# Two transposes per unit moved from TensorE to DMA in an eight-core gated encoder

### What is the reference?

```python
h = rms_norm(x, norm_g) * (1 + scale) + shift
u, v, z_a, q, f, i, z_b, g_a, g_b = split(h @ w_in)
y_a = gelu(u) * (tril(W_s) @ LN(gelu(v)) + b_s) * silu(z_a)           # branch A
k = (1 - lb) * sigmoid(-f)                                            # branch B, per head
S_t = diag(f_t) S_(t-1) + k_t i_t^T ;  o_t = S_t^T silu(q_t)
y_b = rms_norm_head(o) * gnorm_g * silu(z_b)
m = sigmoid(g_a) * (y_a @ w_pa) + sigmoid(g_b) * (y_b @ w_pb)
x = x + gate * (m @ w_o)
```

### Which lines change?

The decayed k of each head goes from kd to kdT by one DMA transpose (128 x 512 bf16) that ScalarE issues; each half block of y goes from szb to ybT by another, eight of either kind in a prompt unit. VectorE's copy of k is gone, and its multiplication by the norm weight now works from SBUF to SBUF, in place. GpSimd's fifth decayed head waits for the first four k transfers to land.

```diff
-    def kt(h):                                   # TensorE
-        e.wait_ge(t_kd.sem, t_kd.at(u, (h + 1) * (1 if q["p"] else 2)))
-        pt = bank(("kt", u, h), t_kt, t_kt.at(u, h + 1))[:, :].bitcast(BF16)
-        for tb in range(4):
-            ins = e.transpose(pt[:, tb * 128:(tb + 1) * 128], kd[:, h % 4, tb * 128:(tb + 1) * 128], identb[:])
-        closes(("kt", u, h), ins)
...
-    if h >= 4: kt(h - 4)                         # after q group h
...
-                        e.wait_ge(t_kt.sem, t_kt.at(u, 4 * hf + 4))
+                        e.wait_ge(t_kt[hf].sem, t_kt[hf].at(u, 4))
...
-    def yT(h):                                   # TensorE, bank, NB transposes of szb
...
-    if i < 4: kt(4 + i)
...
-    if n in (NS + 2, NS + 3) and i % 2 == 0:
-        for h in range(4): yT(4 * (n - NS - 2) + h)
...
+    def kd_tokens(h):                            # ScalarE
+        e.wait_ge(t_kd.sem, t_kd.at(u, (h + 1) * (1 if q["p"] else 2)))
+        e.dma_start(out=kdT[:, :, h * 128:(h + 1) * 128], in_=kd[:, h % 4, :], transpose=True).then_inc(t_kt[h // 4].sem, 16)
+    def y_feat(k):
+        b, hf = k // 2, k % 2
+        e.wait_ge(t_yb.sem, t_yb.at(u, k + 1))
+        e.dma_start(out=ybT[:, 4 * hf:4 * hf + 4, b * 128:(b + 1) * 128], in_=szb[:, b, hf * 512:(hf + 1) * 512], transpose=True).then_inc(t_yd.sem, 16)
...
+    if s >= 7: kd_tokens(s - 7)                  # f stage, steps 7 and 8
...
+    if h in (0, 1, 6, 7): kd_tokens({0: 2, 1: 3, 6: 4, 7: 5}[h])     # after q group h
...
+    if i < 2: kd_tokens(6 + i)
...
+    for n in range(NS):
+        if i == max(4 + 2 * NS, 12 + 2 * n):
+            if n == 0: e.wait_ge(full, nfull[("U", u, NS - 1, 0 if q["p"] else 1)])
+            y_feat(n)
...
-    def k_tokens(h):                             # VectorE
-        e.tensor_copy(out=kdT[:, :, h * 128:(h + 1) * 128], in_=blocks(pbank[...])).then_inc(t_kt.sem, 1)
...
-    def y_feat(h):
-        e.tensor_scalar(out=ybT[:, h, :T], in0=pbank[where[("yT", u, h)]]..., scalar1=pv[:, l, 32 + h:33 + h], op0=ALU.mult)
+    def y_gain(h):
+        e.tensor_scalar(out=ybT[:, h, :T], in0=ybT[:, h, :T], scalar1=pv[:, l, 32 + h:33 + h], scalar2=None, op0=ALU.mult).then_inc(t_yT.sem, 1)
...
+    if i in (len(dense) - 3, len(dense) - 2):
+        e.wait_ge(t_yd.sem, t_yd.at(u + 1, 0))
+        for h in range(4): y_gain(4 * (i - len(dense) + 3) + h)
...
     def decayed(h):                              # GpSimd
         if h >= 4:
-            e.wait_ge(full, nfull[("kt", u, h - 4)])
+            e.wait_ge(t_kt[0].sem, t_kt[0].at(u, 4))
```

More of the change, by code:

```diff
@@ L228, in build_nc @@
         t_xn = tick("x_normed", 8); t_w = tick("ln_k", 8); t_sc = tick("scan", 8)
-        t_ext = tick("ends", 8); t_rel = tick("rel", 8); t_qx = tick("q_rel", 16, 8); t_kt = tick("kd_tok", 8)
+        t_ext = tick("ends", 8); t_rel = tick("rel", 8); t_qx = tick("q_rel", 16, 8)
         t_bn = tick("bn", 12, 6); t_vn = tick("v_normed", 4); t_vo = tick("v_affine", 0, 4); t_at = tick("A_masked", 32, 16)
@@ L243, in build_nc @@
         d_bo = sem("d_bsp_out"); d_bs = tick("d_bsp", 1, step=16); d_sp = [sem("d_sp0"), sem("d_sp1")]
+        t_kt = [tick(f"d_kd_tok{i}", 4, step=16) for i in range(2)]; t_yd = tick("d_y_feat", 8, 4, step=16)
         d_s0 = sem("d_s0"); d_so = sem("d_so"); d_bc = sem("d_bc"); d_vo = sem("d_vo")
@@ L413, in pe_prog @@
                         ada_block(B_Q + h // 4)
-                    if h >= 4:
-                        kt(h - 4)
                 if u == 0:
@@ L478, in outputs @@
                     closes(("o", u, k), ins)
-                def yT(h):
[L482 to L486, removed]
                 for i, (kind, k) in enumerate(dense_order(NB)):
@@ L522, in pe_prog @@
                             ada_block((B_U if kind == "u" else B_ZA) + k // 4)
-                    if i < 4:
-                        kt(4 + i)
                     n = (i - 4) // 2
@@ L529, in pe_prog @@
                         outputs(n - 1)
-                    if n in (NS + 2, NS + 3) and i % 2 == 0:
-                        for h in range(4):
-                            yT(4 * (n - NS - 2) + h)
                 def merge_gates(dc):
@@ L639, in act_prog @@
                             e.activation(out=qx[:, h, 0:NB, 0:128], in_=blocks(C(r)[:, :T]), func=AF.Exp, scale=-1.0).then_inc(t_Eq.sem, 1)
+                    if s >= 7:
+                        kd_tokens(s - 7)
                     for k in i_after(NB, s):
@@ L649, in act_prog @@
                     e.activation(out=xn[:, h % 2, :T], in_=pbank[where[("q", u, h)]][:, :T], func=AF.Silu)._wait_ge(full, nfull[("q", u, h)]).then_inc(t_q.sem, 1)
+                    if h in (0, 1, 6, 7):
+                        kd_tokens({0: 2, 1: 3, 6: 4, 7: 5}[h])
                 def state_bf16(k):
@@ L690, in act_prog @@
                         e.activation(out=E(k % 2)[:, :T], in_=pbank[where[("za", u, k)]][:, :T], func=AF.Silu)._wait_ge(full, nfull[("za", u, k)]).then_inc(t_z.sem, 1)
+                    if i < 2:
+                        kd_tokens(6 + i)
                     n = (i - 3) // 2
@@ L693, in act_prog @@
                         state_bf16(n)
+                    for n in range(NS):
+                        if i == max(4 + 2 * NS, 12 + 2 * n):
+                            if n == 0:
+                                e.wait_ge(full, nfull[("U", u, NS - 1, 0 if q["p"] else 1)])
+                            y_feat(n)
                     n = (i - 6) // 2
@@ L808, in dve_prog @@
                         e.tensor_copy(out=WTs[:, v, :], in_=xT[1][:, v, :])._wait_ge(t_su.sem, 4).then_inc(t_dc.sem, 1)
-                def k_tokens(h):
-                    e.tensor_copy(out=kdT[:, :, h * 128:(h + 1) * 128], in_=blocks(pbank[where[("kt", u, h)]][:, :].bitcast(BF16)[:, :512]))._wait_ge(full, nfull[("kt", u, h)]).then_inc(t_kt.sem, 1)
                 for h in range(8):
@@ L823, in dve_prog @@
                         ada_in(0)
-                    if h >= 4:
-                        k_tokens(h - 4)
                 if u == 0:
@@ L862, in head_gate @@
                     e.tensor_tensor(out=szb[:, b, hf * 512:(hf + 1) * 512], in0=pbank[where[("o", u, k)]][:, :], in1=xn[:, k % 2, :], op=ALU.mult).then_inc(t_yb.sem, 1)
-                def y_feat(h):
-                    e.tensor_scalar(out=ybT[:, h, :T], in0=pbank[where[("yT", u, h)]][:, :].bitcast(BF16)[:, :T], scalar1=pv[:, l, 32 + h:33 + h], scalar2=None, op0=ALU.mult)._wait_ge(full, nfull[("yT", u, h)]).then_inc(t_yT.sem, 1)
+                def y_gain(h):
+                    e.tensor_scalar(out=ybT[:, h, :T], in0=ybT[:, h, :T], scalar1=pv[:, l, 32 + h:33 + h], scalar2=None, op0=ALU.mult).then_inc(t_yT.sem, 1)
                 dense = dense_order(NB)
@@ L892, in dve_prog @@
                         ada_in([("zb", NB - 1), ("zb", 2 * NB - 1), ("v", 2 * NB - 1), ("u", 7), ("za", 7)].index(dense[i]) + 1)
-                    if i < 4:
-                        k_tokens(4 + i)
                     n = (i - 8) // 2
@@ L901, in dve_prog @@
                         next_state(n)
-                    if i % 2 == 0 and n in (NS + 2, NS + 3):
+                    if i in (len(dense) - 3, len(dense) - 2):
+                        e.wait_ge(t_yd.sem, t_yd.at(u + 1, 0))
                         for h in range(4):
-                            y_feat(4 * (n - NS - 2) + h)
+                            y_gain(4 * (i - len(dense) + 3) + h)
                     if d >= 2 * NB + 8:
```

### What does the profiler show before the change?

The page is one execution under the profiler, slowest core; times in us unless marked ns, Lnnn a source line. Parts: engine busy times, 40 slices in busy tenths (PEclk is TensorE's granted clock), DMA queues, the critical chain, the costliest instruction groups (busy, mean ns, idle before and its releaser), DMA issues.

```text
span 3481.6 us, 58077 instructions; the slowest of 8 cores (3462.5 to 3481.6 us)
## 1 busy us (share of the span) xinstructions
PE 3180.5 (91%) x18738; PEld 1613.0 (46%) x19070; DVE 2109.6 (61%) x3969; ACT 1587.0 (46%) x3898; POOL 1521.4 (44%) x1708
## 2 busy tenths in 40 slices
PE   4898898989899999899899999898999999898876
PEld 1444444444454545354444545353545444354645
DVE  4536557475666657484757566584847475664655
ACT  3424445263444545273535454452636263543362
POOL 5343525454552515443643535354534434543232
PEclk9899999999999999999999999999999999999888
DMA  9899888987754364444344343353443433345665
GB/s 186 196 190 200 188 174 171 196 198 195 199 185 173 128 176 158 151 172 157 139 162 152 126 159 122 128 181 139 173 150 135 148 141 134 139 164 195 226 221 182
DMA packets 90898, 583.90 MB, mean 168 GB/s; under 512 B 9456, under 2 KB 20080, under 8 KB 25456
## 3 DMA queue, kind: packets, MB, share of 16 engines
q1 hardware_dynamic: 75920, 471.11, 38.1%
q0 software_dynamic: 14688, 109.06, 19.0%
HBM read 606.35 MB, written 78.64 MB: 197 GB/s over the span
## 4 chain that ended last, share of the span: by engine, by line
PE 59%; DVE 10%; DMA 8%; POOL 8%; ACT 7%; issue 6%; SPq 1%; POOLq 0%; DVEq 0%; ACTq 0%
PE pb L360 46%; PE pb L367 9%; DMA sb_wb<-wall 5%; POOL sb_xa L975 3%; POOL sb_xa L973 3%; DVE sb_st L874 2%; DVE sb_S L857 1%; DMA wsc<-sb_wb 1%; ACT sb_h L595 1%; DMA sb_wb<-wsc 1%; DMA sb_gu<-wall 1%; DVE sb_vtok L883 1%; PE pb L333 1%; ACT sb_Zb L666 1%; ACT sb_fr L700 1%
## 5 line engine op out<-in xcount | busy, mean ns | idle before, releaser
L360 PE MATMUL pb<-sb_h,sb_wb 128*128 128x512 bf16 (+1 forms) x6745 | 1512.9, 373 | 104.1 <-DMA sb_wb<-wall 29.2
L360 PEld LDWEIGHTS pb<-sb_h,sb_wb 128*128 128x128 bf16 x6912 | 673.5, 99 | 824.3 <-issue 160.9
L367 PE MATMUL pb<-sb_wb,sb_h 128*128 128x512 bf16 x3162 | 756.8, 384 | 44.9 <-DMA sb_wb<-wall 26.7
L922 DVE SCALAR_TENSOR_TENSOR sb_fr<-sb_fr,pb 128x512 f32<-128x512 f32 (+1 forms) x288 | 189.5, 658 | 645.6 <-PE pb L360 645.6
L367 PEld LDWEIGHTS pb<-sb_wb,sb_h 128*128 128x128 bf16 x3264 | 314.2, 99 | 389.5 <-issue 60.0
L709 ACT ACTIVATE sb_fr<-pb 128x512 f32<-128x512 f32 (+1 forms) x288 | 165.1, 573 | 701.8 <-PE pb L360 595.1
L1044 POOL TENSOR_TENSOR sb_fr<-sb_fr 128x512 f32<-128x512 f32 (+1 forms) x144 | 173.8, 1209 | 587.9 <-DVE sb_fr L796 587.6
L973 POOL TENSOR_TENSOR sb_xa<-sb_x 128x512 f32<-128x512 f32 (+1 forms) x216 | 232.4, 1081 | 382.2 <-DVE sb_x L935 354.8
L360 PE MATMUL pb<-sb_gu,sb_wb 128*128 128x512 bf16 (+1 forms) x1138 | 257.7, 367 | 0.7
L360 PE MATMUL pb<-sb_kdT,sb_wb 128*128 128x512 bf16 (+1 forms) x1120 | 256.6, 367 | 1.7
L975 POOL TENSOR_TENSOR sb_xa<-sb_xa 128x512 f32<-128x512 f32 (+1 forms) x189 | 242.9, 1285 | 14.8
(11 more groups left out here) (148 smaller groups left out, 4579.7 us busy)
## 6 DMA issues: line engine op xcount, KB each, us to landing
sb_wb<-wsc SPq DMA_DIRECT2D x344, 1024.0 KB, 5.7
sb_wb<-wall POOLq DMA_DIRECT2D x94, 1024.0 KB, 14.5
wsc<-sb_wb SPq DMA_DIRECT2D x48, 1024.0 KB, 9.4
yp<-sb_x SPq DMA_DIRECT2D x8, 2048.0 KB, 7.3
sb_x<-xp SPq DMA_DIRECT2D x7, 2048.0 KB, 12.7
sb_Bsp<-bspd SPq DMA_DIRECT2D x18, 512.0 KB, 7.8
sb_x<-xp POOLq DMA_DIRECT2D x1, 2048.0 KB, 11.0
sb_x<-spw POOLq DMA_DIRECT2D x1, 2048.0 KB, 63.6
```

The costliest lines, as they stand in the source:

```text
L360: ins = e.matmul(p_[:, :T], lhsT=w_[:, kc, j * 128:(j + 1) * 128], rhs=src[:, kc, :T], start=kc == 0, stop=kc == 7)
L367: ins = e.matmul(p_[:, :], lhsT=h_[:, kc, tb * 128:(tb + 1) * 128], rhs=w_[:, kc, :], start=kc == 0, stop=kc == 7)
L922: e.scalar_tensor_tensor(out=gate[k % 4][:, :T], in0=gate[k % 4][:, :T], scalar=1.0, in1=pbank[where[("pm", u, k)]][:, :T], op0=ALU.add, o ...
```

### How fast was the old version?

| | |
|---|---|
| time, median of 3 runs (lowest to highest) | 3543.55 us (3486.61 to 3611.79) |
| the profiled execution: time, span | 3483.14 us, 3481.6 us |
| TensorE busy in the span | 3180.5 us (91%), 18738 matmuls |
| VectorE, ScalarE, GpSimd busy | 2109.6 (61%), 1587.0 (46%), 1521.4 us (44%) |
| DMA, mean | 168 GB/s, 90898 packets |
| chain that ended last | PE 59%, DVE 10%, DMA 8%, POOL 8%, ACT 7%, issue 6% |

### Faster or slower?

Change in run time: +6.1%.

The changed kernel is slower: 1.061 times the kernel before, 95% interval 1.051 to 1.071. The median of four runs is 3801.20 us (3716.07 to 4084.91) against 3523.85 us (3486.61 to 3611.79) for the kernel before; the profiled execution took 3716.07 us, its slowest core 3714.5 us. In some executions one die of the chip, four of its eight cores, shows a lower granted clock and longer spans; ratios here are taken from executions or dies without that, and four such executions of the changed kernel took 3685.01 to 3718.92 us.

The account below looks back on a forecast made before the run. TensorE's stream was taken to set the pace: about 63 us saved by removing its transposes, about 65 us returned as stalls behind ScalarE's DMA issues, so near nothing. Expected 3560 us, range 3450 to 3800 us.

Parts of the forecast that it names:

- near nothing, with the risk on the slow side: Whole kernel: about 63 us saved on TensorE against about 65 us given back; chance 0.43 for slower by over 2%.
- What is removed, 3.6 us a unit of TensorE's stream, all on the path: TensorE's k and y transposes: 3.6 us saved per prompt unit, 2.7 us per sample unit, about 63 us, 1.8%.
- An issue holds ScalarE 1.2 us: ScalarE's DMA issues: each estimated at 1.2 us, about two activations, without a row that prices one.
- The stall stands at the first q groups, 3 to 4 us a unit: Four k issues at the first q groups: some 5 us lateness, 3 to 4 us TensorE stall per unit, about 65 us.
- The five y issues in a row meet a TensorE several banks ahead: ScalarE's five consecutive y issues: TensorE can run several PSUM banks ahead there; no cost was given.
- 128 KB should land in time, except in the first quarter: DMA transposes: 128 KB lands in time, except in the first quarter, where DMA engines are already 90% busy.
- The strongest way to a slower kernel: Issues holding ScalarE 2.5 us or more, or transfers landing late: 10 us per unit, ending near 3700 us.

### Why was the prediction right on the risk and wrong on the sum?

The forecast was 3560 us, 16 us above the 3543.55 us known of the kernel before, "near nothing, with the risk on the slow side", in a range of 3450 to 3800 us. The kernel took 1.061 of the time before. Of 3523.85 us that is 3739 us, high in the range; the plain median of the four runs, 3801.20 us, is 1 us above it. What was right is the risk and its side; the sum was not.

The main cause of the slower kernel is that TensorE's pace was made to hang on small DMA transposes in the first four units, where the weight casts (GpSimd's DMA queue converting the weights to bf16) and their stores keep the DMA engines about 90% busy. Those units took 971 us in place of 837 us. With them alone put back on TensorE they took 837 us again, and the kernel 1.021 of the time before in place of 1.059 (both by the spans of cores 4 to 7). Units 4 to 6, which still have a few casts, lost another 37 us (567 to 604 us). The second cause is five y issues in a row on ScalarE: with the same issues spread behind its squares, units 7 to 15, which have no casts, took 1697 us in place of 1735 us, and less than the 1718 us of the kernel before. All these are sums over the units, the mean of cores 4 to 7, timed from the first group of f to the next unit's.

- **What is removed, 3.6 us a unit of TensorE's stream, all on the path: right where no casts run.** With all transposes issued from SyncE, so that ScalarE was free, units 7 to 15 took 1688 us against 1718 us before, 3.3 us a unit: 1.8 us from the first za group to the first gate, where y's transposes had stood, and 1.7 us from the first q group to the first u group, where k's had stood, less 0.2 us elsewhere. In units 4 to 6 nothing was saved (572 against 567 us).
- **An issue holds ScalarE 1.2 us: right where the DMA engines have room.** The least was 1.19 us and the median 1.26 us over the whole kernel. A plain copy from the same place held it 0.60 us.
- **The stall stands at the first q groups, 3 to 4 us a unit, because four k issues meet full PSUM banks there: too large.** From the first q group to the first u group units 7 to 15 took 389 us with k issued by ScalarE, 377 us with everything issued by SyncE and 393 us before. The k issues of ScalarE so cost 1.3 us a unit there, less than the 1.7 us that they save.
- **The five y issues in a row meet a TensorE several banks ahead: the step that failed for the later units.** The banks were counted, but not who frees them. One bank, that of the last output block, waits for ScalarE's squares, then GpSimd, then VectorE. The five issues stand ahead of those squares and held ScalarE 9.06 us in unit 6; VectorE stood idle 11.97 us and TensorE stopped 4.40 us. The stretch from the first u group to the first za group became 4.1 us a unit longer in units 7 to 15 (195 against 157 us), and with the issues spread 3.3 us of it came back (165 us). This term had been put at nothing. With it the later units add up: 3.5 us saved, 1.3 and 4.1 us lost, 1.9 us a unit slower (1735 against 1718 us).
- **128 KB should land in time, except in the first quarter: the exception was named and given no price, and it is the largest term.** In the changed kernel's trace the median landing of k there was 12.8 us, against 5.4 us later, single issues held ScalarE up to 17.31 us, and the units lost 134 us. The landing times of large plain transfers (5.7 us for 1 MB) were the ground; a transpose of 128 KB took as long as that in the later units (5.4 us).
- **The strongest way to a slower kernel, 10 us a unit and near 3700 us, by issues of 2.5 us or more or by late landings: it met the total, and the mechanism in part.** The profiled execution took 3716 us. In the first four units both of its conditions held (an issue held ScalarE 2.9 us in the mean, and landings were late), at 33 us a unit and not 10. In units 7 to 15 neither did (issues of 1.2 us by the median, landings of about 5 us), and the loss was 1.9 us a unit. That the mean of all units comes to 11.5 us, near the 10 named, is luck. A kernel slower by over 2% was given 0.43, less than no change with 0.47; with a transfer that no row prices, on an engine that frees PSUM in order, it should have been the likeliest case.

Two things stay open. How the 134 us of units 0 to 3 divide between ScalarE standing at the issue and data that lands late: with SyncE issuing, 953 of 971 us remain, but the stretches in which they are lost are others, and SyncE's own standing also delays the weights (TensorE waited 100.7 us for cast weights on core 5, against 66.6 us). In the changed kernel TensorE waited on that core, from 60 to 1080 us, 45.6 us for k to land, 25.3 us for banks that ScalarE itself had to empty (zb) and 50.4 us for the bank behind the squares and VectorE's gating; the kernel before waited nothing for the first two and 9.2 us for the third. Shown is that both come with transposes in the units that have casts and that neither the issuing engine nor the spacing cures them. And the 14 to 29 us that the two sample units lose whenever k goes by DMA transpose (298 us before), and not when k alone is put back on TensorE (297 us) or copied plainly (298 us): why was not tried, and in one run single cores lie 40 us apart there.

### What carries over to other kernels?

A DMA issue is an instruction of the engine that issues it, and it can hold that engine long (1.19 us at best here, 17.31 us at worst); count it in that engine's order, and look which long chain (here squares, rstd, gating, PSUM bank) stands behind it. Before work moves from a busy engine to DMA, look at the DMA's busy tenths at that place of the kernel, not at its mean: the same edit, issued from SyncE, gained 3.3 us a unit at a busy share of 0.51 and lost 29 us a unit at 0.93. Where a stage differs like that, change only the units that have room, and time the stretches, not the whole.

### What did the runs show of the hardware?

- A transposing DMA of 128 x 512 bf16 from SBUF to SBUF held its issuer 1.19 us at least, a plain one of the same tiles 0.60 us; issued from SyncE the transposes held it 1.17 us. The DMA engines' time was 20.4 and 9.7 us per transfer.
- Beside weight casts one issue held ScalarE up to 17.31 us, and five in a row held SyncE 41.34 us, of which the first two took 1.24 us each.
- After stops TensorE's granted clock was lower: 1.00 ahead of a stop of 4.40 us in unit 6, 0.50 behind it. From 52 to 894 us (units 0 to 3) the kernel before was granted 0.96 on core 0; from 53 to 1076 us the changed kernel was granted 0.86 on core 5, and 797.71 us of busy time did fewer matmuls than 758.63 us before. The two rows, first of the kernel before, then of the changed one, are the window, its length, busy time and count of PE, PEld, DVE, ACT, POOL, the granted clock, DMA share and GB/s:

```profile
52.00:894.00 842.00, 758.63 (x4413) 370.67 (x4494) 496.47 (x914) 362.18 (x874) 372.31 (x435) 0.96 0.89 191
```
```profile
53.00:1076.00 1023.00, 797.71 (x4239) 369.42 (x4237) 490.59 (x882) 358.80 (x874) 376.99 (x434) 0.86 0.90 166
```
